# Reordered products ahead of the second group norm, two roots moved between engines, and a first expert index formed from list tops

## The diff under test

TensorE's order behind the last `xbc` column is changed: `y_turned(0)`, the last two turns and the last two products come after three blocks of the output product in place of five, and the second normed half is turned after nine blocks. The root of the second half's norm and that of the own tokens' norm go from GpSimd to ScalarE's Sqrt followed by a VectorE reciprocal. The first head's gate exponents are placed on ScalarE ahead of the third and fourth query copies. The first pick's expert index is formed from the top entry of both lists, ahead of the sums of pairs; GpSimd's waits follow the new count.

```diff
--- before.py
+++ after.py
@@ -67,6 +67,7 @@
 OTHER_ROWS = ((0, 1, 8, 16, 42), (8, 15, 0, 2, 50), (15, 16, 0, 1, 64))
 FIRST_CANDS = 42
 SOON = 8
+CHOSEN_FOR = {0: 1, 1: 2, 3: 3, 8: 4, 16: 5, 24: 6}
 CANDS = 65
 
 
@@ -1120,7 +1121,12 @@
             placed(0)
             turned_out(8)
             turned_out(9)
+            root_table()
             squares_of(1)
+            act.wait_ge(grp_ss, 2)
+            r = side_rows(1)
+            nc.scalar.activation(stat[r, GRP_RSTD:GRP_RSTD + 1], stat[r, GRP_SS:GRP_SS + 1], ACT.Sqrt, scale=1.0 / GW,
+                                 bias=eps[r, 0:1]).then_inc(grp_rstd, 1)
             placed(1)
 
             def q_natural(g):
@@ -1132,6 +1138,13 @@
 
                 act.wait_ge(q_turned, g + 1)
                 nc.scalar.copy(QT[:, 4 * g:4 * g + 4, :].rearrange("p i t -> p (i t)"), M[:, 1, P * g:P * g + P]).then_inc(q_kept, 1)
+
+            def exponents(h):
+
+                act.wait_ge(own_rstd, 2)
+                act.wait_ge(top_sub, h + 1)
+                nc.scalar.activation(BV[:, h, :], BV[:, h, :], ACT.Exp, scale=stat[:, OWN_RSTD + 1:OWN_RSTD + 2])\
+                    .then_inc(top_exp, 1)
 
             for s in range(16):
                 if s % 4 == 3:
@@ -1143,16 +1156,11 @@
                     act.wait_ge(rep_prod, 1)
                     nc.scalar.activation(dot_junk[:, :], Y[:, 0, :], ACT.Square,
                                          accum_out=stat[:, OWN_SS + 1:OWN_SS + 2]).then_inc(own_ss, 1)
+                    act.wait_ge(own_ss, 1)
+                    nc.scalar.activation(stat[:, OWN_RSTD + 1:OWN_RSTD + 2], stat[:, OWN_SS + 1:OWN_SS + 2], ACT.Sqrt,
+                                         scale=1.0 / D, bias=eps[:, 0:1]).then_inc(own_rstd, 1)
+                    exponents(0)
             q_placed(3)
-
-            def exponents(h):
-
-                act.wait_ge(own_rstd, 1)
-                act.wait_ge(top_sub, h + 1)
-                nc.scalar.activation(BV[:, h, :], BV[:, h, :], ACT.Exp, scale=stat[:, OWN_RSTD + 1:OWN_RSTD + 2])\
-                    .then_inc(top_exp, 1)
-
-            exponents(0)
             for j in range(PICKS):
                 if j == SECOND_CHOICE + 1:
                     exponents(1)
@@ -1688,6 +1696,8 @@
 
                 r = side_rows(side)
                 dve.wait_ge(grp_rstd, side + 1)
+                if side:
+                    step.wait(step(nc.vector.reciprocal(stat[r, GRP_RSTD:GRP_RSTD + 1], stat[r, GRP_RSTD:GRP_RSTD + 1])))
                 dve.wait_ge(ssd_in, 16 * SSD_G)
                 nc.vector.scalar_tensor_tensor(out=YO[r, :], in0=YO[r, :], scalar=stat[r, GRP_RSTD:GRP_RSTD + 1],
                                                in1=ssd_g[r, :], op0=ALU.mult, op1=ALU.mult).then_inc(grp_y, 1)
@@ -1781,7 +1791,7 @@
                 o = TOPK * h
                 own = slice(o + part.start, o + part.stop)
                 step.wait(step(nc.vector.tensor_copy(place_f[:, own], PU[:, h, part])))
-                pieces = ((own.start, own.start + 1), (own.start + 1, own.stop)) if own.start == 0 else ((own.start, own.stop),)
+                pieces = ((1, 3), (3, own.stop)) if own.start == 0 else ((own.start, own.stop),)
                 for first, last in pieces:
                     for j in range(first, last):
                         found = step(nc.vector.scalar_tensor_tensor(
@@ -1799,6 +1809,10 @@
                 for n, (first, _, top, pos) in enumerate(lists(h)):
                     step.wait(found[n])
                     placed = step(nc.vector.max_index(pos[:, best], top[:, best], first))
+                if h == 0:
+                    step.wait(placed)
+                    nc.vector.scalar_tensor_tensor(out=expert[:, 0:1], in0=I16[:, 0, 0:1], scalar=float(KEYS), in1=I16[:, 1, 0:1],
+                                                   op0=ALU.mult, op1=ALU.add).then_inc(chosen, 1)
                 pairs = pair_sums(h, FIRST_ROWS)
                 step.wait(placed)
                 indices = step(nc.vector.tensor_copy(I16F[:, 2 * h:2 * h + 2, best], I16[:, 2 * h:2 * h + 2, best]))
@@ -1838,6 +1852,9 @@
             choose_first(0)
             choose_rest(0)
             dve.wait_ge(own_rstd, 1)
+            own_root = stat[:, OWN_RSTD + 1:OWN_RSTD + 2]
+            nc.vector.reciprocal(own_root, own_root).then_inc(own_rstd, 1)
+            dve.wait_ge(own_rstd, 2)
             dve.wait_ge(late_rows, 80)
             nc.vector.scalar_tensor_tensor(out=XR[:, :], in0=Y[:, 0, :], scalar=stat[:, OWN_RSTD + 1:OWN_RSTD + 2],
                                            in1=gain_row[:, :], op0=ALU.mult, op1=ALU.mult).then_inc(x_ready, 1)
@@ -1885,7 +1902,7 @@
                 if j == SECOND_CHOICE:
                     choose_first(1)
                     choose_rest(1)
-                    dve.wait_ge(chosen, 5)
+                    dve.wait_ge(chosen, 6)
                     for n in range(2):
                         nc.vector.tensor_scalar(last_rows[:, n, :], expert[:, PICKS - LAST_PICKS:], 2.0, float(n),
                                                 ALU.mult, ALU.add).then_inc(chosen, 1)
@@ -2025,21 +2042,16 @@
             group_root(0)
             pool.wait_ge(w_used, C0)
             pool.dma_start(keys[:, :, :], keys_in).then_inc(fox_in, 16)
-            pool.wait_ge(peer_consts, 4)
-            group_root(1)
             for j in range(PICKS - LAST_PICKS):
-                if j <= 1 or j % SOON == 0:
-                    pool.wait_ge(chosen, j + 1 if j <= 1 else j // SOON + 2)
-                if j == 3:
-                    pool.wait_ge(own_ss, 1)
-                    inverse_root(stat[:, OWN_RSTD + 1:OWN_RSTD + 2], stat[:, OWN_SS + 1:OWN_SS + 2], D, own_rstd)
+                if j in CHOSEN_FOR:
+                    pool.wait_ge(chosen, CHOSEN_FOR[j])
                 if j >= HOLD:
                     pool.wait_ge(mixed, j - HOLD + 1)
                 pool.indirect_dma_start(held[:, j % HOLD, :], None, experts,
                                         bass.IndirectOffsetOnAxis(ap=expert[:, j:j + 1], axis=0)).then_inc(fetched[j % HOLD], 16)
 
             halves_of_rows = experts.rearrange("e (n d) -> (e n) d", n=2)
-            pool.wait_ge(chosen, 7)
+            pool.wait_ge(chosen, 8)
             for n in range(2):
                 for i in range(LAST_PICKS):
                     j = PICKS - LAST_PICKS + i
@@ -2625,16 +2637,17 @@
 
             own_products(3, 6)
             pe.wait_ge(m2_lo, 1)
-            mixed_out(0, 4)
-            own_products(4, 8)
+            mixed_out(0, 2)
             y_turned(0)
+            mixed_out(2, 3)
             turn(8, 7)
             turn(9, 7)
+            own_products(4, 8)
+            own_products(5, 10).then_inc(y_prod, 1)
             pe.wait_ge(m2_hi, 1)
-            mixed_out(4, 5)
-            own_products(5, 10).then_inc(y_prod, 1)
-            mixed_out(5, 10)
+            mixed_out(3, 9)
             y_turned(1)
+            mixed_out(9, 10)
             pe.wait_ge(m2_hi, 2)
             mixed_out(10, 16)
```

## The program it belongs to

```python
# mixer, end: y is gated, normed per group, joined with y_sc, multiplied with w_out
y = y.reshape(bsz, L, D_SSD) * silu(z)
y_ssd = rmsnorm(y.reshape(bsz, L, SSD_GROUPS, -1), ssd_norm_w.reshape(SSD_GROUPS, -1))
h = h + concatenate([y_ssd, y_sc], -1) @ w_out
n = rmsnorm(h, g_ffn)
# experts: 8 heads, two score lists of 128 keys each, 16 picks a head of 128*128 experts
q = (n @ w_q).reshape(T, 8, 2, 128)
s = einsum('thsd,hskd->thsk', q, sub_keys)
v_half, i_half = top_k(s, 16)
cand = v_half[:, :, 0, :, None] + v_half[:, :, 1, None, :]      # 16 x 16 pairs
best, pos = top_k(cand, 16)
experts = i_half[0][pos // 16] * 128 + i_half[1][pos % 16]
gates = softmax(best)
out = sum_k gelu(n . expert_u[experts]) * gates * expert_v[experts]
```

## The kernel as it stood

| | before |
|---|---|
| median of 3 runs | 609.89 us |
| profiled execution, its time and span | 610.07 us, 608.0 us |
| spans of the 8 cores | 601.5 to 608.0 us |
| busy PE, DVE, ACT, POOL | 86%, 67%, 49%, 12% |
| chain of waits from 480 us on: `held` fetches | 40.1% |

### Its profile

One profiled execution on the slowest core, in us unless ns is written; L12 is line 12 of the kernel. 1 busy time (PEld: TensorE's weight loads), 2 busy tenths in 40 slices (PEclk: granted clock), 3 DMA queues, 4 the chain that ended last, 5 costly groups with the idle time before them and its releaser, 6 DMA issues.

```text
span 608.0 us, 9705 instructions; the slowest of 8 cores (601.5 to 608.0 us)
## 1 busy us (share of the span) xinstructions
PE 525.8 (86%) x3766; PEld 416.6 (69%) x3766; DVE 409.3 (67%) x844; ACT 299.7 (49%) x567; POOL 75.5 (12%) x92
## 2 busy tenths in 40 slices
PE   6998999999999999999999999999999874253333
PEld 5998988888988888888888887787788542000000
DVE  3799989857869667766666668375675163965443
ACT  4679477577968554554545458364634112200001
POOL 2110000000000003200000000031301041264330
PEclk8999999999999999999999999999999975555555
DMA  7784662334522777867776651899999839999993
GB/s 226 237 286 163 185 210 100 126 117 138 172 98 79 247 217 235 247 214 248 232 228 222 192 188 37 275 326 292 339 333 330 298 110 306 351 295 346 342 346 125
DMA packets 33713, 137.69 MB, mean 226 GB/s; under 512 B 4004, under 2 KB 4532, under 8 KB 29572
## 3 DMA queue, kind: packets, MB, share of 16 engines
q1 hardware_dynamic: 28082, 101.71, 51.6%
q0 software_dynamic: 5376, 35.28, 17.3%
q10 hardware_dynamic: 210, 0.09, 0.1%
HBM read 136.92 MB, written 0.13 MB: 225 GB/s over the span
## 4 chain that ended last, share of the span: by engine, by line
PE 70%; DMA 11%; DVE 9%; ACT 4%; issue 3%; POOL 1%; DVEq 0%; POOLq 0%; ACTq 0%
PE Y L2055 31%; PE AO L2055 31%; DMA held<-in_experts,expert 8%; PE M L2055 4%; DVE CV L1312 2%; DVE wl L1179 2%; DMA raw<-in_stream 2%; DMA X<-in_x 1%; DVE dot_junk L1871 1%; ACT wh L660 1%; POOL held L2038 1%; PE M L2147 1%; DVE equal_j L1787 1%; DVE MM L1672 0%; PE Y L2325 0%
## 5 line engine op out<-in xcount | busy, mean ns | idle before, releaser
L2055 PE MATMUL AO<-xhl,wh 128*128 128x256 f32 (+2 forms) x832 | 202.6, 323 | 1.1 <-ACT QK L746 0.6
L1179 DVE TENSOR_TENSOR wl<-raw,wh 128x1024 fp32r<-128x1024 f32 x123 | 150.8, 1233 | 59.2 <-ACT wh L660 58.5
L660 ACT CAST wh<-raw 128x1024 fp32r<-128x1024 f32 x123 | 129.0, 1055 | 45.2 <-PE Y L2055 43.1
L2055 PEld LDWEIGHTS AO<-xhl,wh 128*128 128x128 f32 x832 | 138.6, 190 | 15.9 <-issue 4.5
L2055 PE MATMUL AO<-xhl,wl 128*128 128x256 f32 (+1 forms) x544 | 149.2, 284 | 0.0
L2055 PEld LDWEIGHTS AO<-xhl,wl 128*128 128x128 f32 x544 | 103.0, 189 | 2.7
L2055 PE MATMUL Y<-held,spread 128*32 128x256 f32 x256 | 34.4, 634 | 55.3 <-DVE spread L1880 55.2
L2055 PEld LDWEIGHTS Y<-held,spread 128*32 128x32 f32 x256 | 6.5, 140 | 82.6 <-DVE spread L1880 82.6
L1871 DVE CUSTOM_DVE_ANT_0 dot_junk<-held,XR 128x1024 f32<-128x1024 f32 x32 | 39.2, 1225 | 30.2 <-DMA held<-in_experts,expert 30.1
L1312 DVE SCALAR_TENSOR_TENSOR CV<-UP,colp,CV 128x256 f32<-128x256 f32 x120 | 50.5, 475 | 1.2 <-ACT CV L765 0.9
L2055 PE MATMUL Y<-wh,mlp_ah 128*128 128x512 f32 x128 | 51.1, 399 | 0.2 <-DVE mlp_al L1534 0.2
(11 more groups left out here) (376 smaller groups left out, 813.1 us busy)
## 6 DMA issues: line engine op xcount, KB each, us to landing
raw<-in_stream SPq DMA_DIRECT2D x128, 512.0 KB, 4.5
early<-in_stream SPq DMA_DIRECT2D x32, 512.0 KB, 9.4
wide_raw<-in_stream SPq DMA_DIRECT2D x8, 512.0 KB, 14.9
normed<-in_stream SPq DMA_DIRECT2D x7, 512.0 KB, 11.9
X<-in_stream SPq DMA_DIRECT2D x6, 512.0 KB, 9.9
rowg<-in_post SPq DMA_DIRECT2D x3, 512.0 KB, 5.7
X<-in_x SPq DMA_DIRECT2D x2, 512.0 KB, 8.3
memx<-in_mem SPq DMA_DIRECT2D x1, 1024.0 KB, 9.5
```

The costliest lines, as they stand in the source:

```text
L660: nc.scalar.copy(split_parts(b)[0], place).then_inc(split_hi, 1)
L1179: nc.vector.tensor_tensor(low, weights(b)[0], high.bitcast(F32), ALU.subtract).then_inc(split_lo, 1)
L2055: return nc.tensor.matmul(o, a, b, start=start, stop=stop)
```

## Timing with the edit

The edit saved 0.53% of the run time.

| | before | after |
|---|---|---|
| median of 6 runs each | 609.96 us | 607.41 us |
| profiled execution, its time and span | 610.07, 608.0 us | 607.49, 605.4 us |
| spans of the 8 cores, mean | 605.0 us | 602.5 us |
| first expert fetch issued, mean over the cores | 491.0 us | 488.1 us |
| from there to the end, mean over the cores | 114.0 us | 114.3 us |

The ratio is 0.9947, with a 95% interval from 0.9923 to 0.9971: some 3.2 us faster (1.8 to 4.7). The two means of issue times count from the start of each core's span; the mixer's first gated product (`YO<-Y,Z` of the first half), which the change does not touch, starts at 462.5 us in the mean of either kernel, so the two clocks can be laid beside each other.

A forecast was written before the change was run, and what follows sets the result against it. DMA engines full from 496 us were taken to fix the time from first fetch to end; 1.6 us on the way to the scores and 1.5 us at the first pick sum to 3.1, so 609.9 becomes 606.8 us (604.8 to 608.6).

The forecast's parts named there:

- The way to the scores: Before the first fetches: reordered products 0.75 and about 0.45 us, ScalarE root about 0.5 us; scores about 1.6 us earlier.
- The row of a block at full clock: TensorE's output product: a block's row of 0.64 us, overlapping its neighbour, gave about 0.45 us for another block moved.
- The first pick: From list indices at 491.27 us to stored index at 493.00: of 1.73 us about 0.25 remains, 1.5 us gained.
- The step that failed: Expert stage: earlier gate exponents only let later fetches queue earlier, where the DMA engines are full already.
- The way to the slower side: Earlier fetches slow TensorE's second query-product half; second expert choice late, eight buffers dry some 6 us, end near 612.5 us.

## Looking back

### Why the prediction was right, and where a step of it missed

**The main cause.** The change made the kernel 0.9947 of its time (0.9923 to 0.9971), about 3.2 us, because the first expert rows are asked for 3.0 us earlier: 25.6 us behind the mixer's first gated product in place of 28.5 (means over the cores). From the first fetch to the end it takes 114.0 us before and 114.3 after. That this time is fixed was shown by holding the first fetch of the changed kernel back by 8.0 us: the end came 8.1 us later, at 616.1 us, though the first refill of a released buffer moved by 1.8 us only. That 3.1 us were forecast and 3.2 measured is closer than the interval of 1.8 to 4.7 can vouch for.

**What bounds the stage.** The prediction took the DMA engines to be full from the first fetches on, with no hole opened by another engine. That held: their share is 0.95 to 1.01 in every window read from 493 us to 592 of the slowest core, at 337 GB/s late in the stage. The last 10 us hold hardly any transfer (a share of 0.04 from 595 us on); they are the work on the last rows, and part of the fixed time. The Trainium skill, *DMA: Bandwidth & Descriptors*, section Specifications, puts the share of HBM bandwidth of one core at about 358 GB/s; the trace agrees in its long windows late in the stage, with 337 to 352 GB/s, while a single window of 3 us shows 415 (592 to 595 us of the slowest core before).

**The way to the scores** was put at 1.6 us: 1.2 from the reorder and about 0.5 from the root on ScalarE, which make 1.7. The reorder measured 1.04 us (11.37 to 10.33 from one gated half to the other) and the root 0.47 (2.23 to 1.76 from gate to norm), together 1.5; the reorder was put 0.2 us too high. The sum missed on two of the eight cores, the slowest among them: the granted clock fell to 0.81 while the last output blocks ran, a block stood 0.52 us behind the last in place of 0.43, and the scores came only 0.9 us earlier than on the slowest core before, where the clock fell too, but later. The row of a block at full clock could not show that. That the reorder brings the earlier fall is not shown: with the exponents alone put back to their old place, the same products ran at full clock on all eight cores of the trace.

**The first pick** was put at 1.5 us, from the two ends of the work that it skips. It measured 1.5 on every core (3.04 to 1.51 us from the list maximum to the first issue on the slowest core). Added alone to the kernel before it made 0.9971 of its time (0.9957 to 0.9985), 1.8 us; all the rest of the change without it made 0.9963 (0.9948 to 0.9978), 2.3 us. The two shares do not come out of these times any closer than that.

**The step that failed** is the sentence that the earlier gate exponents only let later fetches queue earlier. On four of the eight cores they make them queue later. ScalarE takes its operations in order here, and the exponents, now ahead of the third query copy, wait for VectorE's whole first choice and for the reciprocal, the normed tokens and the subtraction behind it. On core 5 TensorE waits 8.0 us for that copy, and the ninth fetch, the first into a released buffer, goes out 0.6 us later behind the first gated half than before the change; with the exponents alone put back it goes out 1.4 us earlier than before. On cores 4, 6 and 7 it is 0.1 to 0.7 us later than before in the same way; on cores 0 to 3 the ninth fetch does go out earlier, by 1.3 to 5.4 us. The conclusion, that this part is worth nothing, stood: with the exponents alone put back the ratio is again 0.9947 (0.9930 to 0.9965). With eight buffers ahead and the DMA engines full, a refill 2 us sooner or later on half of the cores was not seen at the end.

**The way to the slower side**, buffers run dry because earlier fetches slow TensorE's second half of the query product, did not come. TensorE does stall there (below), but it did so before too: 3.0 to 4.4 us on cores 0 to 3, and 0.9 to 5.4 after. The DMA engines stayed full until the last rows.

### What to carry to other kernels

Where a stage is a queue of transfers that keeps its DMA engines full until the last one lands, look for the first issue and count what stands ahead of it: here 8.0 us there were 8.1 us at the end. Work on releases, gates or later choices inside the stage pays little as long as the queue has requests: here 2 us in the first refill of a buffer, on half of the cores, were not seen. To form the first request from what is known first (here the top of both lists) is cheap: one operation of 0.16 us brought the first request 1.5 us forward. An operation moved ahead on an engine that works in order brings its own waits along, and holds up what used to run in front of it: check what its inputs wait for before it is moved.

### What the runs showed of the hardware

Instructions of TensorE stall on cores 0 to 3, with nothing to wait for in the trace, when the first fetches fill the DMA engines. The timeline of TensorE's second half of the query product, changed kernel, slowest core:

```profile
490.84 2.98 PE L2067 MATMUL AO<-wide_raw,query_g 128*32 128x128 f32 x68
494.16 0.42 PE L2067 MATMUL AO<-wide_raw,query_g 128*32 128x128 f32 x3 [0.34 <-issue]
494.95 0.47 PE L2067 MATMUL AO<-wide_raw,query_g 128*32 128x128 f32 x3 [0.37 <-issue]
496.45 0.44 PE L2067 MATMUL AO<-wide_raw,query_g 128*32 128x128 f32 x2 [1.03 <-issue]
497.93 0.44 PE L2067 MATMUL AO<-wide_raw,query_g 128*32 128x128 f32 x2 [1.04 <-issue]
```

With the first fetch held back by 8 us the same work runs without a gap on the slowest core, at the same granted clock of 0.81:

```profile
491.10 3.36 PE L2067 MATMUL AO<-wide_raw,query_g 128*32 128x128 f32 x96
```

That ties the gaps to the fetches. What stalls behind them stays open. The profile counts two queues of instructions among the DMA queues, but on core 0 of the changed kernel, with nine such gaps of 5.0 us in total, the trace has no packet of an instruction queue between 490 and 504 us, where all of them lie. On the slowest core the gaps make 5.4 us in total, on cores 4 to 7 there are none, before the change or after.

A switch of ScalarE's table costs 1.29 us in this kernel, on core 5 from the start of the load at 496.03 us to the first exponent at 497.32. The Trainium skill, *ScalarE: Activation LUTs*, section What ACT_TABLE_LOAD costs, states about 1283 ns for the load, which the trace bears out (1.28 us), and a drain of about 1380 ns on top; no such time stands between load and exponent here.
